# Fourier branch: the single row of channel frequency 128, computed for four groups in four column quarters of the array

**Profile.** The page is one execution under the profiler, slowest core; times in us unless marked ns, Lnnn a source line. Parts: engine busy times, 40 slices in busy tenths (PEclk is TensorE's granted clock), DMA queues, the critical chain, the costliest instruction groups (busy, mean ns, idle before and its releaser), DMA issues.

```text
span 2113.1 us, 30534 instructions
## 1 busy us (share of the span) xinstructions
PE 1972.8 (93%) x12364; PEld 1782.6 (84%) x12364; DVE 948.2 (45%) x1489; ACT 640.1 (30%) x1085; POOL 606.4 (29%) x286
## 2 busy tenths in 40 slices
PE   2798988999999999999978999999999999999998
PEld 0597777889888999899967977888898899989996
DVE  3866478454444564330242233455344555433122
ACT  3421232333343321221343222333243332213121
POOL 2632311223222233233323232222222223313331
PEclk7899999999999999999998999999999999999999
DMA  7234333112121122122322221111222112211231
GB/s 276 80 110 145 102 128 120 51 40 91 64 67 51 61 99 70 44 67 75 125 90 90 75 81 67 37 48 41 80 71 71 51 61 89 71 51 60 80 102 78
DMA packets 50956, 172.13 MB, mean 81 GB/s; under 512 B 6656, under 2 KB 7296, under 8 KB 50816
## 3 DMA queue, kind: packets, MB, share of 16 engines
q1 hardware_dynamic: 40736, 145.55, 20.6%
q10 hardware_dynamic: 10080, 24.63, 3.3%
HBM read 162.82 MB, written 7.34 MB: 81 GB/s over the span
## 4 chain that ended last, share of the span: by engine, by line
PE 77%; DVE 14%; issue 3%; DMA 2%; ACT 2%; POOL 1%; ACTq 0%; DVEq 0%; SPq 0%; POOLq 0%
PE ps L1573 53%; PE ps L1461 4%; PE ps L1463 3%; PE ps L1462 3%; DVE mixed L1032 3%; PE ps L1647 2%; PE ps L1666 2%; DMA raw<-in_wstream 2%; PE ps L1675 1%; PE ps L1685 1%; DVE Pm L1291 1%; DVE qr L1196 1%; DVE nmax L1249 1%; PE ps L1727 1%; DVE rt L1187 1%
## 5 line engine op out<-in xcount | busy, mean ns | idle before, releaser
L701 POOL TENSOR_TENSOR wlo<-raw,whi 128x1024 fp32r<-128x1024 f32 x224 | 560.6, 2503 | 1324.4 <-ACT whi L771 1322.4
L1573 PE MATMUL ps<-bufB,whi 128*128 128x320 f32 x2816 | 540.0, 314 | 7.0 <-DVE vn L1144 4.0
L1573 PE MATMUL ps<-bufA,whi 128*128 128x320 f32 x2816 | 540.9, 314 | 2.6 <-DVE z L1411 1.4
L1573 PEld LDWEIGHTS ps<-bufB,whi 128*128 128x128 f32 x2816 | 441.7, 189 | 16.9 <-issue 11.9
L1573 PEld LDWEIGHTS ps<-bufA,whi 128*128 128x128 f32 x2816 | 442.4, 189 | 12.7 <-issue 7.8
L1573 PE MATMUL ps<-bufB,wlo 128*128 128x320 f32 x1408 | 322.7, 310 | 0.0
L1573 PE MATMUL ps<-bufA,wlo 128*128 128x320 f32 x1408 | 322.6, 310 | 0.0
L771 ACT ACTIVATE whi<-raw 128x1024 fp32r<-128x1024 f32 x224 | 237.4, 1060 | 267.2 <-PE ps L1573 120.1
L1573 PEld LDWEIGHTS ps<-bufA,wlo 128*128 128x128 f32 x1408 | 237.3, 189 | 0.0
L1573 PEld LDWEIGHTS ps<-bufB,wlo 128*128 128x128 f32 x1408 | 237.1, 189 | 0.0
L952 ACT ACTIVATE Pm<-ps,nmax 128x640 f32<-128x640 f32 (+2 forms) x160 | 100.0, 625 | 367.2 <-DVE nmax L1249 329.4
(11 more groups left out here) (206 smaller groups left out, 1954.1 us busy)
## 6 DMA issues: line engine op xcount, KB each, us to landing
raw<-in_wstream SPq DMA_DIRECT2D x256, 512.0 KB, 3.3
stage<-in_w_mod SPq DMA_DIRECT2D x16, 512.0 KB, 15.4
out_y_sample<-X ACTq DMA_DIRECT2D x8, 512.0 KB, 2.7
Pm<-in_rpb ACTq DMA_DIRECT2D x12, 256.0 KB, 2.8
X<-in_x_sample SPq DMA_DIRECT2D x4, 512.0 KB, 12.5
xres<-in_x_sample ACTq DMA_DIRECT2D x4, 512.0 KB, 5.3
xres<-out_y_sample ACTq DMA_DIRECT2D x4, 512.0 KB, 5.5
tabs<-in_dft ACTq DMA_DIRECT2D x2, 965.5 KB, 4.6
```

Source lines behind the costliest of these rows:

```text
L701: pool.tensor_tensor(wlo[:, s % SPLITS, :], raw[:, PLAN.entry["W", s] % RAWS, :], whi[:, s % SPLITS, :].bitcast(F32), ALU.subtract).then_i ...
L1573: ins = pe.matmul(ps[:, 2 * b + n, 0:HALF], wt[:, cols], src[:, part, base + k, n * HALF:(n + 1) * HALF], start=k == 0 and wt is hi and pa ...
```

**Starting point.**

| what | value |
| --- | --- |
| time, median of 3 runs | 2116.16 us (2113.1 to 2120.86) |
| profiled execution: time / span | 2114.92 us / 2113.1 us |
| granted TensorE clock, mean | 0.976 |
| TensorE (PE) busy | 1972.8 us, 93% |
| VectorE (DVE) busy | 948.2 us, 45% |
| ScalarE (ACT) busy | 640.1 us, 30% |
| GpSimd (POOL) busy | 606.4 us, 29% |
| chain that ended last: PE / DVE | 77% / 14% |

**Reference program.**

```python
def fourier_mix(h):
    b, l, _ = h.shape
    hg = h.astype(jnp.float32).reshape(b, l, FNET_GROUPS, FNET_GROUP_DIM)   # 4 groups of 256 channels
    f = jnp.fft.fft2(hg, axes=(1, 3), norm='ortho').real
    return f.reshape(b, l, FNET_WIDTH).astype(h.dtype)

y_f = fourier_mix(h)
mixed = ... + g[..., 3, :] * ((y_f * jax.nn.silu(f_gate)) @ p_fnet)
```

**Modification.** The four rows of frequency 128 are computed in FB of group 0, before its U and V. Row n goes to partition 32n of PSUM bank 4. The calls go by operand and then by group, so that calls next to each other write different partitions. VectorE reads each row from its partition in that bank. The number of calls, their shapes and their operands stay.

```diff
                     elif kind == "FB":   # VectorE
                         g = step[1]
                         dve.wait_ge(sems["vcopied"], count.step("vcopied"))
-                        U, row = ps[:, 2 * b, 0:FOLDED], ps[0:1, 4 + g % 2, 0:FOLDED]
+                        U, row = ps[:, 2 * b, 0:FOLDED], ps[32 * g:32 * g + 1, 4, 0:FOLDED]
...
                         cos, sin, alt = pos("cos"), pos("sin"), tab("alt", GROUPS)
-                        for out, c0, n in ((ps[:, 2 * b, :], 128, P), (ps[0:1, 4 + g % 2, :], 256, 1)):
+                        if g == 0:
+                            lines = [ps[32 * n:32 * n + 1, 4, :] for n in range(GROUPS)]
                             for tt in range(2):
-                                pe.matmul(out[:, 0:NYQ], AB[:, tt, g, c0:c0 + n], cos[:, tt, :], start=tt == 0, stop=False)
-                            pe.matmul(out[:, 0:NYQ], ABn[0:GROUPS, g, c0 - 128:c0 - 128 + n], alt, start=False, stop=True)
-                            pe.matmul(out[:, NYQ:FOLDED], AB[:, 2, g, c0:c0 + n], tab("cosp"), start=True, stop=True)
+                                for n, out in enumerate(lines):
+                                    pe.matmul(out[:, 0:NYQ], AB[:, tt, n, 256:257], cos[:, tt, :], start=tt == 0, stop=False)
+                            for n, out in enumerate(lines):
+                                pe.matmul(out[:, 0:NYQ], ABn[0:GROUPS, n, 128:129], alt, start=False, stop=True)
+                            for n, out in enumerate(lines):
+                                pe.matmul(out[:, NYQ:FOLDED], AB[:, 2, n, 256:257], tab("cosp"), start=True, stop=True)
+                        out = ps[:, 2 * b, :]
+                        for tt in range(2):
+                            pe.matmul(out[:, 0:NYQ], AB[:, tt, g, 128:256], cos[:, tt, :], start=tt == 0, stop=False)
+                        pe.matmul(out[:, 0:NYQ], ABn[0:GROUPS, g, 0:P], alt, start=False, stop=True)
+                        pe.matmul(out[:, NYQ:FOLDED], AB[:, 2, g, 128:256], tab("cosp"), start=True, stop=True)
                         out = ps[:, 2 * b + 1, :]
```

**After the run.** Change in run time: -0.45%.

The kernel after takes 2107.40 us (median of 10 runs, 2100.47 to 2110.91), the kernel before 2116.14 us (10 runs, 2110.81 to 2123.03). The ratio is 0.9955, with a 95% interval of 0.994 to 0.9969: a gain of 9.5 us, between 6.6 and 12.7 (the two medians lie 8.7 us apart). The profiled execution took 2108.29 us, its span is 2106.5 us.

A forecast was written before the change was run, and what follows sets the result against it. TensorE was taken to set the pace around the change. The rows' 14.3 us would shrink to 8.3 us or a little less, gaining 6 to 8 us, so 2108.5 us was forecast, within 2102.5 to 2114.

The forecast's parts named there:

- TensorE sets the pace there, so what leaves it leaves the time.: Around the changed rows, from FB through the gate projections, TensorE runs without a gap, so its savings shorten the time.
- At most 14.3 us can go, eight rows at 1.79 us.: Frequency-128 rows in both layers: eight at 1.79 us on the chain, 14.3 us or 0.68% of the time, bound the gain.
- The two records of a float32 call block the queue, so only about two quarters are in flight, and 8.3 us stays.: Likeliest case for the rows: in-order queue, second record delays the next quarter; 14.3 us shrinks to 8.3, gain 6 to 8.
- the case that the prediction named second: Rows' matmuls overlap by four across the quarters: about 4 us left, gain 10 to 11 us; no separate chance given.
- another place of the kernel: Existing writes in two column halves: 61 ns per record against 105 ns full-width, taken as overlap of 1.7.
- VectorE's side doesn't show.: VectorE's work unchanged; group 0 gets U and V some 2 us later, hidden by TensorE's 14 us of projections.
- Each change of quarter might empty the array, about 2120 us.: Rival for the rows: no overlap, each switch costs some 0.1 us for 32 calls, near 2120 us; no separate chance given.
- the sum that was written: Rows' 14.3 us times 61/105 leaves 8.3 us or a little less, a gain of 6 to 8 us.

**Why the prediction was right in the time and wrong in a step.**

The main cause of the gain is that the rows' matmuls run in all four column quarters of TensorE at once. In the kernel after, the four rows of a layer take 1.85 us of the chain that ended last; with the same gathered calls sent to one quarter they take 6.34 us, and the kernel takes 2114.35 us instead of 2107.40. In what follows U is the cosine part of a group, V its sine part, and FB the step that computes them. Each float32 call appears in the trace as two records; the first eight calls of a layer's rows, those with the cosine table, make the 16 cosine records.

- *TensorE sets the pace there, so what leaves it leaves the time.* Right for the Fourier branch. The chain of the kernel after runs through FB and the projections on TensorE without a gap, and each FB stretch between its projections is 5.9 us shorter (62.2 to 56.3 us in either layer, by the starts in the chains).
- *At most 14.3 us can go, eight rows at 1.79 us.* Nearly right as a price: 2 x 1.85 = 3.7 us is left of it. Not in the sum was that V had also paid for standing behind a narrow row: its first four records took 1.06 us there and 0.87 us behind U. V saves these 0.19 us in all four groups of a layer, and U of the first group, now behind the rows, pays them once: three times 0.19 us a layer, 1.1 us in all.
- *The two records of a float32 call block the queue, so only about two quarters are in flight, and 8.3 us stays.* This is the step that failed: 3.7 us stays, not 8.3. A queue blocked in that way would start the 16 cosine records of the change in nine sets of about 0.215 us, 1.9 us by that estimate; they took 0.98 us, in four sets. With the calls put group by group, so that four records of a quarter stand ahead of the next quarter's, they still took 1.00 us, against 1.83 us in two quarters and 3.56 us in one. The factor goes with the number of quarters (3.56 / 0.98 = 3.6 for four), and the case that the prediction named second, overlap of four with about 4 us left, is the one that holds. The prediction had sized it by another place of the kernel, where records in two column halves advance 61 ns each and full-width ones 105 ns. Of halves only two can be in flight at all, so that ratio could not tell a limit of the queue from the number of halves. The ratio itself, 1.7, was also read too low: the eight half-width records are few, and the first pair is 0.16 us ahead of the second. Behind that, four half-width records (two pairs) fit in the time of two full-width ones, as cuts of the trace before at 532.74 and 652.63 us show; so the halves overlapped by two, as many as there are.

```profile
532.56 0.39 PE L1685 MATMUL ps<-AT,V 128*64 128x128 f32 x4
...
652.43 0.38 PE L1666 MATMUL ps<-ident,Pm 128*128 128x128 f32 x2
```

The same trace spoke against a blocked queue too. Cut at 532.30 us, it shows the first two half-width records starting together; with the queue held up by the second record of a call, the first would have started alone.

```profile
532.29 0.33 PE L1685 MATMUL ps<-AT,V 128*64 128x128 f32 x2
```

- *VectorE's side doesn't show.* Right: the copies of the rows from partitions 0, 32, 64 and 96 are as many as before and take 553 ns in the median instead of 548, and TensorE waits for nothing in the Fourier stretch of either layer. Of the first group only U comes later, by 1.85 us; its V ends about as long after the start of FB as before (5.05 us instead of 4.98).
- *Each change of quarter might empty the array, about 2120 us.* It didn't happen: four records of four quarters start within about 0.02 us, and the block of four rows takes 1.85 us where one row took 1.79.

2108.5 us was forecast and 2107.4 us measured, but not by the sum that was written. The change took more from TensorE (11.7 us in place of 6 to 8), and the runs kept about 9.5 of it; 11.7 is inside the interval of 6.6 to 12.7 us. In the profiled pair, whose spans differ by 6.6 us, the difference lies in one stretch: the middle of the second layer, code that wasn't changed, took 606.6 us at a granted clock of 0.99 instead of 600.2 us at 1.00. So that the time agreed so closely was in part luck: the overlap was sized too small, and in the profiled pair a lower clock elsewhere took back what it gave beyond that. Whether the runs as a whole lost as much to the clock isn't shown.

The Trainium skill, "TensorE: Matmul & The Clock Gate", section "Measured speedup vs the span model", has 2.38 times for three column tiles side by side; the 3.6 times of four quarters here agree with overlap of that kind. The same page, in its section "The mechanism", says that matmuls start and end strictly in program order; the run with the calls group by group disagrees, 1.00 us for the 16 cosine records where that order would need about 2.8, and the measurement decides.

**What to carry to other kernels.**

A matmul with one column of weights takes TensorE as long as one with 128 (0.22 us a record in both), so several narrow ones that share a stage are best sent to different column quarters: the time fell with the number of quarters, 3.56, 1.83 and 0.98 us for the same 16 records in one, two and four quarters, and over these 16 the order of the calls hardly mattered (1.00 us group by group). Before a factor is carried over from another place of the trace, look at the starts of the single records there: they show whether the factor is a limit of the queue or only the number of tiles in use, and whether a slow first step has spoilt the mean of a short run. And put narrow calls together: a row alone between two wide blocks also cost the block behind it 0.19 us.

**What was not expected of the hardware.**

TensorE let later records run in a free quarter while earlier ones of a busy quarter had still to start: 1.00 us for the 16 records put group by group.

The same unchanged TensorE code of the second layer's middle took 6.4 us longer in the profiled run of the kernel after. There the granted clock fell to 0.50 (1.2 GHz, the lower of its two levels) five times, from 1267.5, 1356.3, 1486.0, 1598.6 and 1680.6 us, for 3.4 us each; in the run before it fell once, from 1489.4 us. Half the clock for 3.4 us costs some 1.7 us, so four more falls make about 6.8 us, an estimate from these rows. The first of them, kernel after (the first matmul behind a wait for VectorE of 1.89 us, and the stretch with the fall: its length in us, busy us and records of TensorE's matmuls, its weight loads, VectorE, ScalarE and GpSimd, then the granted clock, DMA share and GB/s):

```profile
1266.03 0.50 PE L1461 MATMUL ps<-whi,bufB 128*128 128x512 f32 x1 [1.89 <-DVE rt L1187]
...
1267.60:1270.90 3.30, 3.30 (x10) 2.62 (x10) 0.00 (x0) 0.00 (x0) 0.00 (x0) 0.50 0.00 0
```

The same place in the kernel before, with the same wait and no fall:

```profile
1272.68 0.50 PE L1461 MATMUL ps<-whi,bufB 128*128 128x512 f32 x1 [1.89 <-DVE rt L1187]
...
1274.30:1277.60 3.30, 3.30 (x20) 2.83 (x20) 0.00 (x0) 1.20 (x2) 0.00 (x0) 1.00 0.00 0
```

So the wait alone does not decide whether the clock falls behind it. The time of this stretch goes with the time at the lower level in all five traces: 600.2 us with 3.4 us of it in the kernel before, 603.2 with 10.2 in the run with one quarter, and 606.1, 606.5 and 606.6 with 17.1 in those with two quarters, with the calls group by group, and in the change.

Over whole spans the granted clock was 0.973 in the profiled run after and 0.976 in the one before. The runs of the kernel before, taken by themselves, go with that number: 2110.74 us at 0.978 and 2121.26 us at 0.972. Over 13 of its runs the mean is 0.975, over the 10 of the kernel after it is 0.974. Whether the changed place of that code in time lowers its clock, or chance does, these runs leave open; what is shown is that the part of the gain which the profiled pair lacks was lost there and not in the Fourier branch.
